# An expert block's 96 places moved from partitions 0 to 95 onto three of each four of 128 partitions

**Profile.** How to read it: one execution, slowest core, us unless ns; L and a number is a source line. 1 busy time by engine, 2 the same in 40 slices (tenths; PEclk the granted TensorE clock), 3 DMA queues, 4 the chain that set the end, 5 groups by cost and what they waited for, 6 DMA issues and landing times.

```text
span 1119.9 us, 18353 instructions
## 1 busy us (share of the span) xinstructions
PE 1072.6 (96%) x5829; PEld 788.4 (70%) x5829; DVE 812.1 (73%) x1605; ACT 632.2 (56%) x932; POOL 239.8 (21%) x204
## 2 busy tenths in 40 slices
PE   6999999999999999999999999999999999999991
PEld 5998458998559786566666666666666667666661
DVE  4734824647733254689998999999999998889893
ACT  4384344434724432566676666766666676667663
POOL 1001220210000111322233322323223332332231
PEclk8999999999999999999999999999999999999996
DMA  9501325061932543999999999999999999999955
GB/s 304 217 1 59 144 110 227 30 277 66 401 115 123 235 181 117 263 304 362 364 368 371 367 362 370 360 366 357 371 365 370 365 365 364 365 359 355 359 142 176
DMA packets 63557, 301.70 MB, mean 269 GB/s; under 512 B 13175, under 2 KB 15843, under 8 KB 36886
## 3 DMA queue, kind: packets, MB, share of 16 engines
q1 hardware_dynamic: 47038, 261.93, 60.8%
q0 software_dynamic: 16480, 39.24, 14.7%
HBM read 282.65 MB, written 36.17 MB: 285 GB/s over the span
## 4 chain that ended last, share of the span: by engine, by line
PE 89%; DMA 5%; DVE 2%; ACT 2%; issue 1%; SPq 1%; DVEq 0%; POOLq 0%; ACTq 0%
PE pair L188 18%; PE pair L1988 15%; PE pair L2013 15%; PE pair L1979 10%; PE pair L1995 8%; PE pair L1744 5%; PE pair L1966 5%; PE pair L1648 3%; DMA regB<-in_exp_w_down 2%; PE pair L1871 2%; PE pair L1939 1%; PE pair L1826 1%; PE pair L2002 1%; PE pS L1951 1%; DMA regA<-in_w_in 1%
## 5 line engine op out<-in xcount | busy, mean ns | idle before, releaser
L771 POOL DMA_INDIRECT acc_rows<-regL x64 | 120.4, 1881 | 423.3 <-DMA acc_rows<-regL 218.1
L2013 PE MATMUL pair<-hi_parts,act_parts 128*96 128x512 f32 x512 | 163.2, 400 | 1.2 <-DVE act_parts L1586 1.2
L1988 PE MATMUL pair<-hi_parts,x_parts 128*96 128x512 f32 x512 | 132.4, 401 | 0.0
L2013 PEld LDWEIGHTS pair<-hi_parts,act_parts 128*96 128x96 f32 x512 | 79.6, 165 | 28.2 <-DVE act_parts L1586 1.3
L1988 PEld LDWEIGHTS pair<-hi_parts,x_parts 128*96 128x96 f32 x512 | 79.7, 165 | 27.8 <-issue 1.9
L188 PE MATMUL pair<-h_hi,w_parts 128*128 128x260 f32 x384 | 83.2, 285 | 0.4 <-DVE y_lo L1170 0.4
L755 POOL DMA_INDIRECT regL<-h_rows,regL x67 | 70.2, 1048 | 58.8 <-DVE regL L1432 29.7
L1582 DVE TENSOR_TENSOR regB_lo<-regB,hi_parts 128x2048 fp32r<-128x2048 f32 x32 | 73.1, 2284 | 10.0 <-ACT hi_parts L1084 10.0
L1582 DVE TENSOR_TENSOR regA_lo<-regA,hi_parts 128x2048 fp32r<-128x2048 f32 x32 | 73.1, 2284 | 8.3 <-ACT hi_parts L1084 8.3
L1592 DVE TENSOR_SCALAR regL<-pair,regL 96x512 f32<-96x512 f32 x64 | 47.7, 745 | 41.0 <-PE pair L2013 40.6
L1066 ACT ACTIVATE regL<-pair 96x256 f32<-96x256 f32 x64 | 24.2, 379 | 93.3 <-PE pair L1995 93.2
(11 more groups left out here) (364 smaller groups left out, 2438.4 us busy)
## 6 DMA issues: line engine op xcount, KB each, us to landing
regA<-in_exp_w_gate SPq DMA_DIRECT2D x32, 1024.0 KB, 9.2
regA<-in_exp_w_up SPq DMA_DIRECT2D x32, 1024.0 KB, 16.9
regA<-in_exp_w_down SPq DMA_DIRECT2D x32, 1024.0 KB
regB<-in_exp_w_down SPq DMA_DIRECT2D x32, 1024.0 KB, 19.6
regB<-in_exp_w_gate SPq DMA_DIRECT2D x16, 1024.0 KB
regB<-in_exp_w_up SPq DMA_DIRECT2D x16, 1024.0 KB
regC<-in_exp_w_gate SPq DMA_DIRECT2D x16, 1024.0 KB, 9.1
regC<-in_exp_w_up SPq DMA_DIRECT2D x16, 1024.0 KB, 19.4
```

The lines of the kernel that those rows point to most:

```text
L771: pool.indirect_dma_start(acc_rows, bass.IndirectOffsetOnAxis(ap=sidx[0:SLOTS, r:r + 1].bitcast(U32), axis=0), yX[r][0:SLOTS, :], None, bo ...
L1988: pe.matmul(gu_out, x_parts[:, x, k, :], hi, start=False, stop=False, skip_group_check=True)
L2013: ins = pe.matmul(pair[2][0:SLOTS, h, :], act_parts[:, x, k, :], w[:, k, h * 512:(h + 1) * 512], start=k == 0 and s == 0, stop=k == KF - 1 ...
```

**Timings so far.**

| | before |
|---|---|
| measured time, median of 3 | 1120.57 us (1118.73 to 1123.2) |
| span of the profiled execution | 1119.9 us |
| TensorE matmuls (PE) | 1072.6 us, 96% |
| TensorE weight loads (PEld) | 788.4 us, 70% |
| VectorE (DVE) | 812.1 us, 73% |
| ScalarE (ACT) | 632.2 us, 56% |
| GpSimd (POOL) | 239.8 us, 21% |
| chain that ended last | PE 89%, DMA 5%, DVE 2%, ACT 2% |

**Computes.**

```python
def body(acc, blk):
    tok, wt, e = blk
    xb = h_pad[tok]
    a = jax.nn.silu(xb @ w_gate[e]) * (xb @ w_up[e])
    yb = (a @ w_down[e]).astype(jnp.float32) * wt[:, None]
    return acc.at[tok].add(yb), None
```

**Modification.** The 96 places of a block lie on partitions 0, 1, 2, 4, 5, 6, 8 and so on, and every fourth partition is without a token. Indirect transfers, transposes and products take all 128 partitions or columns. Copies out of a transpose take three of each four columns; the fourth ones, and the fourth columns of the one-hot matrix, are set to zero once. Which rank of token lies on which place changes as well (the four iotas). The buffers grow from 96 to 128 columns and some lie elsewhere.

```diff
+BANKS, LIVE, WIDE = P // 4, 3, 4
...
+        def live(v):
+
+            return v.rearrange("p k (g q) -> p k g q", q=WIDE)[:, :, :, 0:LIVE]
+
+        def live_of(v):
+            return v.rearrange("p k (g q) -> p k g q", g=BANKS, q=WIDE)[:, :, :, 0:LIVE]
...
+            ranks = iots.rearrange("p (a b m c i) -> p a b m c i", a=2, b=2, m=4, c=2)
...
-                                           (iots, [[1, 16], [16, SLOTS // 16]], 0, 0), (whole[:, :, 0], [[P, NTT]], -FAR, 0),
+                                           *((ranks[:, :, j, :, c], [[8, 2], [2, 4], [32, LIVE]], 16 * (j ^ c) + c, 0) for j in range(2) for c in range(2)),
+                                           (whole[:, :, 0], [[P, NTT]], -FAR, 0),
...
+            pool.memset(x_parts[:, :, :, :].bitcast(F32), 0.0).then_inc(gath_zero, 1)
+            pool.memset(act_parts[:, :, :, :].bitcast(F32), 0.0).then_inc(gath_zero, 1)
+            pool.memset(hX, 0.0).then_inc(gath_zero, 1)
+            pool.memset(oneh, 0.0).then_inc(gath_zero, 1)
...
-                pool.indirect_dma_start(gath[g][0:SLOTS, :], None, h_rows,
-                                        bass.IndirectOffsetOnAxis(ap=idx[0:SLOTS, r:r + 1].bitcast(U32), axis=0),
+                pool.indirect_dma_start(gath[g], None, h_rows,
+                                        bass.IndirectOffsetOnAxis(ap=idx[:, r:r + 1].bitcast(U32), axis=0),
...
-                pool.indirect_dma_start(acc_rows, bass.IndirectOffsetOnAxis(ap=sidx[0:SLOTS, r:r + 1].bitcast(U32), axis=0),
-                                        yX[r][0:SLOTS, :], None, bounds_check=limit, oob_is_err=False,
+                pool.indirect_dma_start(acc_rows, bass.IndirectOffsetOnAxis(ap=sidx[:, r:r + 1].bitcast(U32), axis=0),
+                                        yX[r], None, bounds_check=limit, oob_is_err=False,
...
-                a.copy(x_parts[:, 0, 0:HALF_K, :].rearrange("p k n -> p (k n)"), pair[1][:, 0, 0:HALF_K * SLOTS]).then_inc(x_hi, 1)
+                a.copy(live(x_parts[:, 0, 0:HALF_K, :]), live_of(pair[1][:, 0, 0:HALF_K * P])).then_inc(x_hi, 1)
...
-                v.tensor_tensor(oneh, iots.unsqueeze(1).to_broadcast((P, NTT, SLOTS)),
-                                slot[:, :, bass.ds(e, 1)].to_broadcast((P, NTT, SLOTS)), ALU.is_equal)
+                v.tensor_tensor(live(oneh), iots.rearrange("p (g q) -> p g q", q=LIVE).unsqueeze(1).to_broadcast((P, NTT, BANKS, LIVE)),
+                                slot[:, :, bass.ds(e, 1)].unsqueeze(3).to_broadcast((P, NTT, BANKS, LIVE)), ALU.is_equal)
...
-                    ins = pe.matmul(pS[0:SLOTS, 0, 0:6], oneh[:, t, :], rhsw[:, t, :], start=t == 0, stop=t == NTT - 1)
+                    ins = pe.matmul(pS[:, 0, 0:6], oneh[:, t, :], rhsw[:, t, :], start=t == 0, stop=t == NTT - 1)
...
-                    ins = pe.transpose(pair[1][:, k // 4, (k % 4) * SLOTS:(k % 4 + 1) * SLOTS], g3[0:SLOTS, k, :], ident[0:SLOTS, 0:SLOTS])
+                    ins = pe.transpose(pair[1][:, k // 4, (k % 4) * P:(k % 4 + 1) * P], g3[:, k, :], ident[:, :])
...
-                            ins = pe.matmul(pair[2][0:SLOTS, h, :], act_parts[:, x, k, :], w[:, k, h * 512:(h + 1) * 512],
+                            ins = pe.matmul(pair[2][:, h, :], act_parts[:, x, k, :], w[:, k, h * 512:(h + 1) * 512],
```

More of the change, by code:

```diff
@@ L279, in trunk @@
             pass
-        with nc.sbuf_tensor("unused_L3", [P, 10872], F32), nc.sbuf_tensor("x_parts", [P, 2, CUT_K, SLOTS], F32R) as x_parts:
+        with nc.sbuf_tensor("unused_L3", [P, 10872], F32), nc.sbuf_tensor("x_parts", [P, 2, CUT_K, P], F32R) as x_parts:
             pass
-        with nc.sbuf_tensor("unused_L4", [P, 12216], F32), nc.sbuf_tensor("act_parts", [P, 2, KF, SLOTS], F32R) as act_parts:
+        with nc.sbuf_tensor("unused_L4", [P, 12664], F32), nc.sbuf_tensor("act_parts", [P, 2, KF, P], F32R) as act_parts:
             pass
@@ L410, in trunk @@
         ET = view(regL, 8032, P)
-        oneh = view(regL, 8160, NTT * SLOTS // 2).bitcast(BF16).rearrange("p (t n) -> p t n", t=NTT)
+        oneh = view(regL, 14168, NTT * P // 2).bitcast(BF16).rearrange("p (t n) -> p t n", t=NTT)
         whole, part = view(regL, 8400, NTT, 2), view(regL, 8410, NTT, NE)
@@ L420, in trunk @@
         gath = [view(regL, 8824 + D * j, D) for j in range(PAIR)]
-        hX = view(regL, 12024, KD - CUT_K, SLOTS)
+        hX = view(regL, 12408, KD - CUT_K, P)
         logT = view(regL, 13944, 2, HALF)
-        sil = view(regL, 12920, FE)
+        sil = view(regL, 13432, FE)
         act = view(regL, 13176, FE)
@@ L507, in sq_at @@
             return 1 + (m - 1) % 2 if m else 0
+        def live(v):
+            return v.rearrange("p k (g q) -> p k g q", q=WIDE)[:, :, :, 0:LIVE]
+        def live_of(v):
+            return v.rearrange("p (k g q) -> p k g q", g=BANKS, q=WIDE)[:, :, :, 0:LIVE]
         def turns(eng):
@@ L742, in _ @@
                 pool.memset(gath[j], 0.0).then_inc(gath_zero, 1)
+            pool.memset(x_parts[:, :, :, :].bitcast(F32), 0.0).then_inc(gath_zero, 1)
+            pool.memset(act_parts[:, :, :, :].bitcast(F32), 0.0).then_inc(gath_zero, 1)
+            pool.memset(hX, 0.0).then_inc(gath_zero, 1)
+            pool.memset(oneh, 0.0).then_inc(gath_zero, 1)
             pool.wait_ge(row_table, 1)
-            pool.wait_ge(gath_zero, PAIR)
+            pool.wait_ge(gath_zero, PAIR + 4)
             n_turns = turns(pool)
@@ L1058, in _ @@
             a.wait_ge(row_table, 1)
+            a.wait_ge(gath_zero, PAIR + 4)
             n_turns = turns(a)
@@ L1065, in silu @@
                     a.wait_ge(act_b, b)
-                a.activation(sil[0:SLOTS, :], pair[0][0:SLOTS, 0, 0:FE], ACT.Silu).then_inc(silu_b, 1)
+                a.activation(sil, pair[0][:, 0, 0:FE], ACT.Silu).then_inc(silu_b, 1)
             def turn(b):
                 a.wait_ge(turned, b + (1 + RING))
-                a.copy(x_parts[:, 0, 0:HALF_K, :].rearrange("p k n -> p (k n)"), pair[1][:, 0, 0:HALF_K * SLOTS]).then_inc(x_hi, 1)
-                a.copy(hX.rearrange("p k n -> p (k n)"), pair[1][:, 1, (CUT_K - HALF_K) * SLOTS:HALF_K * SLOTS])
-                a.copy(x_parts[:, 0, HALF_K:CUT_K, :].rearrange("p k n -> p (k n)"),
-                       pair[1][:, 1, 0:(CUT_K - HALF_K) * SLOTS]).then_inc(turned_a, 1)
+                a.copy(live(x_parts[:, 0, 0:HALF_K, :]), live_of(pair[1][:, 0, 0:HALF_K * P])).then_inc(x_hi, 1)
+                a.copy(live(hX), live_of(pair[1][:, 1, (CUT_K - HALF_K) * P:HALF_K * P]))
+                a.copy(live(x_parts[:, 0, HALF_K:CUT_K, :]),
+                       live_of(pair[1][:, 1, 0:(CUT_K - HALF_K) * P])).then_inc(turned_a, 1)
             def at(b):
@@ L1077, in at @@
                 a.wait_ge(down_made, b + RING)
-                a.copy(act_parts[:, 0].rearrange("p k n -> p (k n)"), pair[0][:, 1, 0:KF * SLOTS]).then_inc(at_hi, 1)
+                a.copy(live(act_parts[:, 0]), live_of(pair[0][:, 1, 0:KF * P])).then_inc(at_hi, 1)
             def cut_down(r, b, q):
@@ L1095, in down @@
                 a.wait_ge(sidx_ready, b + 2)
-                a.activation(yX[r][0:SLOTS, 0:512], pair[2][0:SLOTS, 0, :], ACT.Copy, scale=swl[0:SLOTS, r:r + 1]).then_inc(down_a, 1)
+                a.activation(yX[r][:, 0:512], pair[2][:, 0, :], ACT.Copy, scale=swl[:, r:r + 1]).then_inc(down_a, 1)
             cut_gate_up(0, 0, 0)
@@ L1428, in slots @@
                 v.wait_ge(slots_made, b + 1)
-                v.tensor_reduce(sums[0:SLOTS, r, :], pS[0:SLOTS, 0, 0:6].rearrange("p (s c) -> p s c", s=2), AX.X,
+                v.tensor_reduce(sums[:, r, :], pS[:, 0, 0:6].rearrange("p (s c) -> p s c", s=2), AX.X,
                                 ALU.add).then_inc(summed, 1)
                 v.wait_ge(summed, b + 1)
-                v.tensor_scalar(idx[0:SLOTS, r:r + 1].bitcast(U32), sums[0:SLOTS, r, 0:1], float(FAR), None, ALU.add).then_inc(idx_ready, 1)
+                v.tensor_scalar(idx[:, r:r + 1].bitcast(U32), sums[:, r, 0:1], float(FAR), None, ALU.add).then_inc(idx_ready, 1)
             def leave_gate_up(r, b, halves=(0, 1)):
@@ L1447, in _ @@
             v.wait_ge(rw_in, 32)
-            v.wait_ge(consts, 15)
+            v.wait_ge(consts, 18)
             over = lambda x, n: x.unsqueeze(1).to_broadcast((P, NTT, n))
@@ L1545, in _ @@
             n_turns = turns(v)
+            v.wait_ge(gath_zero, PAIR + 4)
             onehot_(0)
@@ L1561, in keep @@
                 v.wait_ge(rows_left, b + 1)
-                v.tensor_copy(swl[0:SLOTS, r:r + 1], sums[0:SLOTS, r, 1:2])
-                v.tensor_copy(sidx[0:SLOTS, r:r + 1].bitcast(U32), idx[0:SLOTS, r:r + 1].bitcast(U32)).then_inc(sidx_ready, 1)
+                v.tensor_copy(swl[:, r:r + 1], sums[:, r, 1:2])
+                v.tensor_copy(sidx[:, r:r + 1].bitcast(U32), idx[:, r:r + 1].bitcast(U32)).then_inc(sidx_ready, 1)
             def turn(b):
@@ L1567, in turn @@
                     v.wait_ge(x_hi if n == 1 else turned_a, b + 1)
```

(19 more changed lines are left out.)

**Forecast.** TensorE was taken to bound the expert stage, at 9.98 us a block. From 1,120 us, 1 us off for row transfers and 2 us on for wider TensorE blocks gave 1,121 us, range 1,111 to 1,130.

**Outcome.** The kernel needs nearly the same time, 0.2% more.

The changed kernel takes 1122.57 us (median of 20, 1120.15 to 1124.26) against 1120.8 us (median of 20): ratio 1.002, 95% interval 1.001 to 1.0029, or 1 to 3 us slower. The profiled execution has a span of 1118.2 us.

A forecast was written before the change was run, and what follows sets the result against it.

The forecast's parts named there:

- The slower rival: Expert stage's 30 split products: half of 48 ns extra load shows, 64 blocks grow by 46 us; chance of slower 0.25.

**Why the time came out as forecast and three of its reasons did not.**

The main cause of the measured 0.2% is the width of the products, most of whose cost is paid back elsewhere. With 128 instead of 96 stationary columns in the products alone, the kernel took 1127.79 us instead of 1120.31, a block 10.127 us instead of 9.980, or 8.8 us over sixty blocks. In the changed kernel quicker slot products give some 4 us of that back (0.07 us a block), and 2.3 us of stalls on late weights are gone, so some 2 us are left: sixty blocks are 2.1 us longer. With the products narrowed again and the rest as in the changed kernel it took 1117.64 us, about 5 us less. The forecast of 1,121 us, no change, with a range of 1,111 to 1,130, held the measured 1122.57 us. Its sum was 1 us off for the row transfers and 2 us on for TensorE, and that it held is luck in part: errors of 9, 4 and 2 us nearly cancel.

- "TensorE sets the time in the expert stage, 9.98 us a block; the other engines and the row transfers wait for it, not it for them": right for undisturbed blocks, in which TensorE's instructions follow without a gap in the kernel before, in the changed one and in the three variants. Taken for the whole loop it missed 2.3 us of stalls in sixty blocks before, which averaged 10.02 us.
- "A load of 128 columns takes 190 ns and stays hidden under a product's 0.235 us, so wide products cost nothing": this step failed, in the changed kernel by 0.12 us a block in the 30 products of high and low parts and by 0.03 in the four of whole float32. Loads grew from 165 to 190 ns, still shorter than a product's step, and yet the 30 split products took 7.17 us (4.28 and 2.89) instead of 7.05, about 4 ns each. Load and product overlap, but the step is not simply the longer of the two; what sets it no run shows. The slower rival had the right direction and was six times too large, at 24 ns a product.
- "The five slot products cost up to a third more": wrong in sign. They fell from 0.21 to 0.14 us a block. The load of a bf16 one-hot matrix took 124 ns at 96 columns and 97 ns at 128. The Trainium skill, "TensorE: Matmul & The Clock Gate", section "Weight-path perf modes", states that the fast weight load is on when the number of weights is 128 and the type is not FP32. The bf16 loads agree with that. Fp32r loads went the other way, 190 against 165 ns.
- "Better spread row transfers are off the path inside the loop, worth 1 us at its ends": this step failed. At the loop's start the first gather's wait fell by 0.3 us, from 2.48 to 2.17. Inside it TensorE's own waits were only 1.7 us, but they ended a chain that began with w_down landing late, 19.6 us after its issue in the median; ScalarE waited 45.3 us for it in all. Row transfers and weights share the DMA engines, whose busy share was full, 1.01 to 1.02 in each 100 us from 480 to 980 us; it was 0.99 to 1.01 in the changed kernel too, so the share alone does not tell whose weights come late. The weights fell behind from block to block: w_down landed after 12.1 us from 480 to 560 us, after 25.1 from 880 to 960, and almost all waits lie after 880 us. With the rows spread over 128 partitions and narrow products, w_down landed after 9.4 and 9.6 us there, all stalls were gone with a block of 9.96 us, and the kernel took 1117.64 us. With the one-hot matrix widened alone, an undisturbed block of 9.93 us was given back as 4.5 us of stalls in 60 blocks, and the kernel took 1121.38 us.
- "Transposes of 128 rows cost at most 0.05 us a block, copies of three of each four columns cost as much as before": right. The row transposes' stretch is 0.80 against 0.81 us, and ScalarE's copy of 384 elements takes 0.49 against 0.48 us in the mean.

A longer block ends the stalls as well: with wide products alone no engine waited for weights either, though w_down still fell behind there, from 10.6 to 15.2 us. It is the run with narrow products that separates the two, since its block is no longer than before. The changed kernel has both, a longer block and the spread, so how its 2.3 us divide between them is not shown; its loads stay level (9.1 and 9.4 us) as only those of the two kernels with spread rows do.

**What to carry to other kernels.**

A stage in which TensorE looks full can still have DMA right behind it: ask when the weights land, whether that time grows from block to block, and who waits for them on the other engines, not only what TensorE waits for. A stall total of 2.3 us in 60 blocks was here the end of a backlog that grew all along, and a gain of 0.05 us a block on TensorE turned into waits. Widening the stationary side to the full 128 columns is not free under 512-column products (2 to 4 ns each, 30 in a block), and it made the short bf16 products quicker. Where a layout is wanted for the transfers, try to close its gaps before the products: that difference was about 5 us here, in a variant that adds each place's result to another token's row, so what the right order would cost on top is not measured.

**What the runs showed of the hardware that was not expected.**

- Five bf16 loads and products of 6 columns take 0.14 us at 128 stationary columns and 0.21 at 96; the fp32r loads go the other way, 190 against 165 ns.
- The row transfers' queue moved 39.24 and 39.27 MB, the same in effect, before and after, in 16,480 and 20,672 packets, and the loads of w_down landed after 19.6 and 9.4 us: how the rows lie on the partitions (and the order of ranks that changed with it) changes when other transfers land. The page's HBM totals rose by 8.8 MB read and 8.4 MB written, as much as the 32 more places of each row transfer would come to at 4 KB each, though the queue's bytes did not rise; which of the two counts is right is not shown. The Trainium skill, "DMA: Bandwidth & Descriptors", section "The descriptor swizzle", states that in a transfer to 128 partitions each engine serves two groups of four neighbouring partitions. By that map, an estimate, three of each four would be six places for each of 16 engines. No run here shows single DMA engines, so neither that the row transfers are divided this way nor how 96 partitions were divided before is shown, and so the reason stays open.
- GpSimd's gather instruction grew from 1048 to 1989 ns in the mean, and nothing waited for it: its span is no cost while the rows are there in time.
